# A hybrid decoder layer on eight cores: the first block of w_in taken along with x, own keys and values stored three tiles at once, shared rows for the first dilation of the sample tokens

## The chip, the cores and the metric

The kernel runs on the 8 cores of one Trainium2 chip. Every core runs the same program on its own data and no core waits for another. The metric is the device time of the slowest core in microseconds (us).

Each core has five engines that run their own instruction lists and meet through semaphores: TensorE (PE, matmuls), VectorE (DVE), ScalarE (ACT), GpSimd (POOL) and SyncE (SP). In this kernel SP issues plain transfers and POOL issues the ones that turn f32 in memory into bf16 on chip; both kinds run on the same 16 DMA engines of the core.

## The reference

One layer of a hybrid decoder. Two new prompts of 4096 tokens and 32 sample sequences of 4 new tokens share the weights:

```python
h = rmsnorm(x, attn_norm_w)
proj = h @ w_in                       # GLA q, k, v, gate, low-rank gate; attention q, k, v
gla_o = gla_chunked(gq, gk, gv, log_a, s0)
outs, lses = ...                      # dilated window attention, (window, dilation) = (128,1) (512,4) (2048,16)
att_o = combine_dilations(outs, lses)
x = x + concat(gla_part, att_part) @ w_out
y = x + square(relu(rmsnorm(x) @ w_up)) @ w_down
```

The new attention keys and values are outputs too. A sample token i (0 to 3) attends, for a dilation D, to the 129 rows `2048 + i - D*j`, j = 0 to 128, of a buffer that holds 2048 cached rows followed by the new rows. For D = 1 the rows j = 1 to 128 of token i are the cache rows from 1920 + i on, and the last i of them are new rows.

## The kernel before, in words

**Tiling.** A core owns 1024 prompt tokens and 16 sample tokens (4 sequences), 1040 columns in all. x comes transposed, as 16 chunks `kc` of 128 features by 1024 tokens (512 KB each, f32). Before its own tokens it works through the three 1024-token spans in front of them ("norms" n = 1, 2, 3) for the GLA state and for older keys and values; n = 0 is the own span.

**Order.** `STEPS` is one list of steps, built by `all_steps`, and each engine's front function walks it and does its share of each step. The first stage is the norm of the own span: `("nx", 0, kc)` for kc = 0 to 15, `("nr", 0)`, `("nc", 0)`. The next holds the own projections: `("ov", which, c, ti)` is one tile of 128 tokens by 256 columns of own keys (`which` 0) or values (1), c = 0 to 3, ti = 0 to 8 (ti 8 is the 16 sample tokens), so 8 blocks of 9 tiles; the steps of the next norm are spread through it. Then come the stages of the spans n = 1 to 3, with 48 sample units `("su", k)` spread through them, then the own GLA stage, attention, w_out, the MLP and the last norm.

**Norm of the own span.** SP loads chunk kc into one of four buffers `xc` (`sp_x`, L1780; from the fifth on it waits until the buffer was read by ACT and DVE). ACT squares it (L893), PE sums the squares with an all-ones matrix (`pe_ssq`, L480, two matmuls of 512 columns), DVE multiplies it by the norm weight into `hb` (L1222). ACT turns the sums into the row `rB` (L906 to L912), PE turns that row into a column (L504, f32), and ACT copies it to `rcol`. The scale of the norm is applied when a tile leaves PSUM, so `hb` needs only x. DVE and ACT also take the 16 sample columns `xs_all` at kc = 0 (L1225, L896).

**Constants.** SP issues `nw`, three chunks of x, then seven small constants that end with `sbias`, then `xs_all`, then the fourth chunk. PE, ACT and DVE start with a wait for all constants up to `sbias`.

**Weights.** w_in comes in 64 blocks through three buffers `wblk`. `pool_w` (L1576) issues a block two ahead of the one that PE is at, and waits till the third-last was read. At the start it issues three at once.

**Own keys and values.** `pe_tm` (L538) does one tile as 16 matmuls of 256 columns, into the next of five PSUM banks. ACT takes it out into `kout` (L945, three buffers of one tile), DVE copies it as bf16 into `vst` (L1243), SP stores it (L1802, L1804, 128 KB each), and ACT may write the buffer again when the store has landed, three tiles later.

**Sample units.** 48 units: 4 sequences by 4 tokens by 3 dilations, the dilation running fastest, so that unit k uses the buffers `Kt[k % 3]` and `Vt[k % 3]` and the first dilation always has buffer 0. `pool_rows` (L1613 to L1618) loads the 128 rows of each. DVE adds the bias of the unit from `sbias`, one row of biases for each dilation.

## Time and profile before

| | us |
|---|---|
| median of 3 runs | 2439.15 |
| lowest and highest | 2438.80 and 2439.51 |
| the profiled execution | 2440.98 |
| its span, core 1 (the slowest) | 2439.5 |

The span is the time from the first to the last instruction of the slowest core; the profiled execution's time has 1.5 us around it. PE is busy for 2249.0 us, 92% of the span, with 16384 matmuls; PEld is its weight load, which runs beside it. DVE is busy for 807.5 us, ACT for 599.4 us, POOL for 366.9 us. So the time is that of PE's work plus its gaps: what counts is where PE idles or runs at the lower clock, and what ends each gap.

### The profile page before, as it was taken

How to read it: one execution, taken by the hardware profiler on the slowest of the kernel's cores; microseconds unless marked ns; L12 is line 12 of the kernel's file. 1: busy time of each engine (PE TensorE's matmuls, PEld its weight loads, DVE VectorE, ACT ScalarE, POOL GpSimd, SP SyncE). 2: the span in 40 equal slices, each digit the busy share in tenths (PEclk: the TensorE clock that was granted, in tenths of full speed). 3: DMA queues.
4: the chain of work that ended last, by engine and by line, in shares of the span. 5: the costliest groups of instructions: out<-in, count | busy, mean ns of one | idle time of the engine just before them, and what ended most of it. 6: DMA issues, size and time to landing. Idle time of an engine off the chain costs nothing.

```text
span 2439.5 us, 42937 instructions; the slowest of 8 cores (2419.2 to 2439.5 us)
## 1 busy us (share of the span) xinstructions
PE 2249.0 (92%) x16384; PEld 1547.8 (63%) x16384; DVE 807.5 (33%) x1372; ACT 599.4 (25%) x1165; POOL 366.9 (15%) x501
## 2 busy tenths in 40 slices
PE   2999999999999998886688799999999999999997
PEld 0776566676677675563566466666666666666666
DVE  1122243533344313333233312333332324232336
ACT  2222053333222124445244212101101010101014
POOL 0000111221122002122344553000000000000000
PEclk8999999999999998896788799999999999999999
DMA  8577487999799752313552283633525151625303
GB/s 208 136 196 183 106 182 158 170 188 187 149 181 185 145 100 53 70 36 104 133 128 61 57 185 78 130 70 70 93 46 105 35 104 36 124 46 108 64 24 141
DMA packets 115419, 279.07 MB, mean 114 GB/s; under 512 B 12266, under 2 KB 61546, under 8 KB 104196
## 3 DMA queue, kind: packets, MB, share of 16 engines
q0 software_dynamic: 36800, 161.76, 38.1%
q1 hardware_dynamic: 78420, 114.57, 16.3%
q8 instruction: 136, 2.23, 0.4%
q14 instruction: 63, 0.52, 0.1%
HBM read 403.66 MB, written 34.38 MB: 180 GB/s over the span
## 4 chain that ended last, share of the span: by engine, by line
PE 82%; DMA 8%; issue 3%; ACT 2%; DVE 2%; SPq 2%; POOL 1%; DVEq 0%; ACTq 0%; POOLq 0%
PE ps L833 19%; PE ps L857 18%; PE ps L538 16%; PE ps L526 14%; PE ps L800 4%; PE ps L731 2%; DMA wblk_n<-wflat 2%; PE ps L749 2%; DMA v_own<-kout_k 2%; PE ps L600 1%; DMA k_own<-kout_k 1%; PE ps L762 1%; DMA sbias_c<-sbias 1%; DMA xres_o<-xT 1%; DMA xc_n<-xT 1%
## 5 line engine op out<-in xcount | busy, mean ns | idle before, releaser
L538 PE MATMUL ps<-wblk_n,hb_n 128*128 128x256 bf16 (+1 forms) x4288 | 489.9, 274 | 14.1 <-ACT kout_k L945 10.6
L538 PEld LDWEIGHTS ps<-wblk_n,hb_n 128*128 128x128 bf16 (+1 forms) x4288 | 415.5, 98 | 78.6 <-issue 20.8
L857 PE MATMUL ps<-HT_m,wd_m 128*128 128x348 bf16 (+3 forms) x3072 | 453.9, 310 | 0.3 <-ACT HT_m L1180 0.3
L833 PE MATMUL ps<-hb_n,wu_m 128*128 128x348 bf16 (+1 forms) x3072 | 452.7, 310 | 0.0
L526 PE MATMUL ps<-hb_n,wblk_n 128*128 128x512 bf16 (+4 forms) x2192 | 413.3, 349 | 0.0
L857 PEld LDWEIGHTS ps<-HT_m,wd_m 128*128 128x128 bf16 x3072 | 300.1, 98 | 151.6 <-issue 1.0
L833 PEld LDWEIGHTS ps<-hb_n,wu_m 128*128 128x128 bf16 x3072 | 300.2, 98 | 151.3 <-issue 0.2
L526 PEld LDWEIGHTS ps<-hb_n,wblk_n 128*128 128x128 bf16 (+1 forms) x2192 | 215.1, 99 | 187.4 <-issue 14.8
L1180 ACT ACTIVATE HT_m<-rl_m 128x348 bf16<-128x348 f32 (+1 forms) x192 | 94.4, 492 | 751.4 <-DVE rl_m L1517 751.4
L1537 DVE TENSOR_TENSOR x1T_o<-x1T_o,ps 128x348 f32<-128x348 f32 (+3 forms) x384 | 196.0, 515 | 238.2 <-PE ps L857 238.2
L1517 DVE SCALAR_TENSOR_TENSOR rl_m<-ps,rB_n 128x348 f32<-128x348 f32 (+1 forms) x192 | 99.7, 519 | 354.2 <-PE ps L833 354.2
L731 PE MATMUL ps<-aqT_a,akT_a 128*128 128x128 bf16 (+3 forms) x448 | 73.9, 308 | 26.9 <-DVE Sout_g L1436 17.4
L800 PE MATMUL ps<-AT_t,wblk_n 128*128 128x348 bf16 (+1 forms) x576 | 88.2, 313 | 3.1 <-DVE x1T_o L1504 3.1
L480 PE MATMUL ps<-sqb_n,onesb_c 128*128 128x512 bf16 x128 | 43.9, 429 | 47.0 <-ACT sqb_n L893 46.9
L1291 DVE TENSOR_TENSOR prod_s<-Kt_s,qb_s 128x1024 f32<-128x1024 bf16 x48 | 58.7, 1223 | 79.6 <-DMA Kt_s<-ck 66.7
L1576 POOL DMA_DIRECT2D wblk_n<-wflat x68 | 38.9, 573 | 304.4 <-PE ps L526 144.2
L731 PEld LDWEIGHTS ps<-aqT_a,akT_a 128*128 128x128 bf16 (+1 forms) x448 | 55.1, 162 | 45.0 <-issue 40.0
L1004 ACT ACTIVATE gv_g<-ps,rsq_c 128x256 bf16<-128x256 f32 x96 | 45.0, 472 | 157.2 <-PE ps L538 156.9
L1123 ACT ACTIVATE et_a<-ps 128x512 f32<-128x512 f32 (+1 forms) x96 | 55.8, 594 | 109.6 <-PE ps L731 108.5
L749 PE MATMUL ps<-ptl_a,vg_a 64*128 64x32 bf16 (+3 forms) x736 | 63.8, 243 | 19.1 <-DVE attf_a L1459 13.2
L1012 ACT ACTIVATE vst_s<-ps,rcol_c 128x256 bf16<-128x256 f32 x64 | 30.3, 474 | 201.0 <-PE ps L538 201.0
L800 PEld LDWEIGHTS ps<-AT_t,wblk_n 128*128 128x128 bf16 x576 | 56.7, 99 | 32.4 <-issue 3.4
(203 smaller groups left out, 1731.2 us busy)
## 6 DMA issues: line engine op xcount, KB each, us to landing
wblk_n<-wflat POOLq DMA_DIRECT2D x52, 1024.0 KB, 12.2
xc_n<-xT SPq DMA_DIRECT2D x80, 512.0 KB, 10.6
wu_m<-wu_flat POOLq DMA_DIRECT2D x16, 2048.0 KB, 12.9
wd_m<-w_down POOLq DMA_DIRECT2D x16, 2048.0 KB, 24.2
Kt_s<-ck POOLq DMA_DIRECT2D x32, 256.0 KB, 13.8
Vt_s<-cv POOLq DMA_DIRECT2D x32, 256.0 KB, 12.4
xres_o<-xT SPq DMA_DIRECT2D x16, 512.0 KB, 6.6
y_own<-ytok_f SPq DMA_DIRECT2D x8, 1024.0 KB, 3.9
```

The lines of the kernel that those rows point to most:

```text
L526: ins = e.o.matmul(ps[0:m, 0:nc_], lhsT=wv[:, kc, wc:wc + m], rhs=hb[n % 2][:, kc, c0:c0 + nc_], start=kc == 0, stop=kc == 15)
L538: ins = e.o.matmul(ps[0:m, 0:ncols], lhsT=hb[n % 2][:, kc, t0:t0 + m], rhs=wv[:, kc, 0:ncols], start=kc == 0, stop=kc == 15)
L731: ins = e.o.matmul(ps[0:nk, c0:c0 + nq], lhsT=k[:, k0:k0 + (nk - 1) * kst + 1:kst], rhs=aqT[:, h, q0:q0 + (nq - 1) * qst + 1:qst], start=T ...
L749: e.o.matmul(PS.f32("aN", h, hf)[:, o:o + (nc_ - 1) * ost + 1:ost], lhsT=v[0:nk, t, e0:e0 + 128], rhs=P[0:nk, c0:c0 + nc_], start=first an ...
L800: ins = e.o.matmul(PS.f32("wo", dc, p)[:, 0:n], lhsT=w[:, ac, dc % 2 * 128:dc % 2 * 128 + 128], rhs=AT[:, ac, c0:c0 + n], start=ac == 0, s ...
L833: ins = e.o.matmul(ps[:, 0:n], lhsT=ub[:, kc, fc * 128:(fc + 1) * 128], rhs=hT[:, kc, c0:c0 + n], start=kc == 0, stop=kc == 15)
L857: ins = e.o.matmul(ps[:, 0:n], lhsT=wd[g % 2][:, fc, dc * 128:(dc + 1) * 128], rhs=HT[g % 2][:, fc, c0:c0 + n], start=f8 == 0, stop=f8 == 7)
L1123: e.o.activation(out=et[u % 4][0:n, :], in_=PS.f32("aS", h, i)[0:n, :], func=AF.Exp, scale=SCALE).then_inc(*S["et"].hit(h, i))
L1180: e.o.activation(out=HT[g % 2][:, fc, c0:c0 + n], in_=rl[k % 3][:, 0:n], func=AF.Square).then_inc(*S["hb"].hit(g, fc, p))
L1291: e.o.tensor_mul(out=prod[:], in0=Kt[k % 3][:], in1=qb[tok % 2][:]).then_inc(*S["kq"].hit(k))
L1517: e.o.scalar_tensor_tensor(out=rl[k % 3][:, 0:n], in0=PS.f32("up", g, fc, p)[:, 0:n], scalar=0.0, in1=frB[:, c0:c0 + n], op0=ALU.max, op1= ...
L1537: e.o.tensor_add(out=x1T[:, dc, c0:c0 + n], in0=x1T[:, dc, c0:c0 + n], in1=PS.f32("dn", g, dc, p)[:, 0:n]).then_inc(*S["x2"].hit(g, dc, p))
```

## The change

It has three parts.

1. **The start.** The new function `pe_first` does the first block of own keys (c = 0, all 9 tiles) one chunk kc at a time, right behind `pe_ssq` of that chunk. Its nine tiles stand side by side in five PSUM banks, two to a bank, and are finished by chunk 15. Banks 5 to 7 hold the sums of squares and the column. At the start POOL issues one block of weights only; the second is issued after DVE's step for chunk 9 and the third after that for chunk 13. SP issues `onesb` right behind the first chunk of x. The engines no longer wait for all constants: DVE waits for `nw`, PE for `onesb`, ACT for none, and the steps that use the others wait there.
2. **The stores.** `kout` becomes three buffers of three tiles (9 KB a partition instead of 3). Tiles 0 to 2 of a block go to buffer 0, 3 to 5 to buffer 1, 6 to 8 to buffer 2, and one transfer stores three tiles (384 KB; in buffer 2 two tiles and the sample rows). ACT waits for the store of the same buffer of the block before. The larger buffers lie over more of the arrays of the sample units, so `staged` waits for all these stores ahead of the first unit.
3. **The sample units of the first dilation.** For i = 0 all 128 cache rows are loaded in one transfer. For i = 1 to 3 the rows stay in the buffer and only the new row i - 1 is written over row i - 1. The bias table has one row of biases for each i of the first dilation.

```diff
+    def pe_first(e, kc):
+        if kc == 0:
+            for b in range(5):
+                PS.take(e, ("first", b), S["kout"].at(0, 0, min(2 * b + 1, 8)))
+                ...
+        wv = wblk[0][:, 0:4096].rearrange("p (kc n) -> p kc n", kc=16)
+        e.wait_ge(*S["d_w0"].at(0))
+        pe_hT(e, 0, kc)
+        for ti in range(9):
+            m, last = 128 if ti < 8 else 16, ti % 2 == 1 or ti == 8
+            ins = e.o.matmul(PS.f32("okv", 0, 0, ti)[0:m, ti % 2 * 256:ti % 2 * 256 + 256], lhsT=hb[0][:, kc, ti * 128:ti * 128 + m], rhs=wv[:, kc, :],
+                             start=kc == 0 and ti % 2 == 0, stop=kc == 15 and last)
...
-                i = (which * 4 + c) * 9 + ti
-                if i >= 3:
-                    e.wait_ge(*S[f"d_ko{i % 3}"].at(i - 3))
+                q, m = ti // 3, 128 if ti < 8 else 16
+                if which or c:
+                    pw, pc = (which, c - 1) if c else (0, 3)
+                    e.wait_ge(*S[f"d_ko{q}"].at(pw, pc))
+                    e.wait_ge(*S["kbf"].at(pw, pc, min(3 * q + 2, 7)))
...
+            if kind == "nx" and n == 0 and st[2] in (9, 13):
+                e.wait_ge(*S["hx"].at(0, st[2]))
+                pool_w(e, ("okv", 0, 0), (st[2] - 5) // 4)
...
-        if D == 1:
-            e.o.dma_start(out=t[0:112, :], in_=cache[j, r0:r0 + 112, :]).then_inc(*sem.hit(k))
-            e.o.dma_start(out=t[112:128 - i, :], in_=cache[j, r0 + 112:r0 + 128 - i, :]).then_inc(*sem.hit(k))
-            if i:
-                e.o.dma_start(out=t[128 - i:128, :], in_=new[4 * j:4 * j + i, :]).then_inc(*sem.hit(k))
+        if D > 1:
+            e.o.dma_start(out=t[:, :], in_=cache[j, r0:r0 + 127 * D + 1:D, :]).then_inc(*sem.hit(k))
+        elif i == 0:
+            e.o.dma_start(out=t[:, :], in_=cache[j, r0:r0 + 128, :]).then_inc(*sem.hit(k))
         else:
-            e.o.dma_start(out=t[:, :], in_=cache[j, r0:r0 + 127 * D + 1:D, :]).then_inc(*sem.hit(k))
+            e.o.dma_start(out=t[i - 1:i, :], in_=new[4 * j + i - 1:4 * j + i, :]).then_inc(*sem.hit(k))
...
-        e.wait_ge(*S["d_consts"].at(7))
+        e.wait_ge(*S["d_ones"].at())
```

How this stands on the engines, first on PE from its first instruction, before. The names: `sqb_n` squares of x, `onesb_c` the all-ones matrix, `hb_n` the weighted x, `wblk_n` a block of w_in, `rB_n` the row of norm factors.

```order
L480 MATMUL ps<-sqb_n,onesb_c 128x512 x32
L497 MATMUL ps<-sqs_c,onesb_c 128x16 x16
L504 MATMUL ps<-identf_c,rB_n 128x1 x8
L504 MATMUL ps<-identf_c,rB_n 16x1
L538 MATMUL ps<-wblk_n,hb_n 128x256 x128
L538 MATMUL ps<-wblk_n,hb_n 16x256 x16
```

And on PE in the kernel after, the last two chunks of x and what follows them:

```order
L480 MATMUL ps<-sqb_n,onesb_c 128x512 x2
L495 MATMUL ps<-wblk_n,hb_n 128x256 x8
L495 MATMUL ps<-wblk_n,hb_n 16x256
L480 MATMUL ps<-sqb_n,onesb_c 128x512 x2
L519 MATMUL ps<-sqs_c,onesb_c 128x16 x16
L495 MATMUL ps<-wblk_n,hb_n 128x256 x8
L495 MATMUL ps<-wblk_n,hb_n 16x256
L529 MATMUL ps<-identf_c,rB_n 128x1 x8
L529 MATMUL ps<-identf_c,rB_n 16x1
L563 MATMUL ps<-wblk_n,hb_n 128x256 x16
```

The 144 matmuls of the first block have moved from behind the column (L504) to between the sums of squares, nine behind each pair; what follows the column is now the second block.

On SP, the start of its list before:

```order
L1911 DMA nw_c<-nw 128x58
L1780 DMA xc_n<-xT 128x1024 x3
L1915 DMA identf_c<-identf 128x128
L1915 DMA identb_c<-identb 128x128
L1915 DMA onesb_c<-onesb 128x128
L1915 DMA Uf_c<-U 128x128
L1915 DMA Ub_g<-Ub 16x16
L1916 DMA wgk_g<-wgk 17x512
L1917 DMA sbias_c<-sbias 128x24
L1919 DMA xs_all_c<-xsT 128x16x16
L1780 DMA xc_n<-xT 128x1024
L1780 DMA xc_n<-xT 128x1024 [waits sq,hx] x15
```

After, of the same place:

```order
L1952 DMA nw_c<-nw 128x58
L1818 DMA xc_n<-xT 128x1024
L1954 DMA onesb_c<-onesb 128x128
L1818 DMA xc_n<-xT 128x1024 x2
L1958 DMA identf_c<-identf 128x128
```

Only `onesb` has moved up; `xs_all` and the fourth chunk of x still stand behind all the constants.

On POOL, loads of rows for the sample units k = 3 (first dilation, i = 1) and its neighbours, before (`Kt_s`, `Vt_s` the buffers, `ck`, `cv` the cache, `k_s`, `v_s` the new rows):

```order
L1613 DMA Kt_s<-ck 112x1024 [waits kq]
L1614 DMA Kt_s<-ck 15x1024
L1616 DMA Kt_s<-k_s 1x16x64
L1576 DMA wblk_n<-wflat 128x2048 [waits full]
L1576 DMA wblk_n<-wflat 128x4096 [waits full]
L1613 DMA Vt_s<-cv 112x1024 [waits full]
L1614 DMA Vt_s<-cv 15x1024
L1616 DMA Vt_s<-v_s 1x16x64
```

And after:

```order
L1656 DMA Kt_s<-k_s 1x16x64 [waits kq]
L1613 DMA wblk_n<-wflat 128x2048 [waits full]
L1613 DMA wblk_n<-wflat 128x4096 [waits full]
L1656 DMA Vt_s<-v_s 1x16x64 [waits full]
```

The two weight blocks stand between the same two waits, with four transfers fewer around them.

## Rows read from the trace of the kernel before

**Rows 1.** Cores: span from first to last instruction, mean granted TensorE clock

```profile
core 1: 2439.5 us, clock 0.951
...
core 7: 2436.7 us, clock 0.953
```

**Rows 2.** Chain that ended last, from the start: start, us, what

```profile
8.39 23.37 DMA sbias_c<-sbias
...
69.15 19.17 PE ps L538 x160
```

**Rows 3.** Timeline to 90 us: start, us, engine, line, operation, [idle before, releaser]

```profile
8.81 8.52 SPq L1919 DMA_DIRECT2D xs_all_c<-xsT  x1
...
60.07 0.75 DVE L1222 TENSOR_SCALAR hb_n<-xc_n,nw_c 128x1024 bf16<-128x1024 f32 x1 [1.32 <-DMA xc_n<-xT]
...
65.47 3.68 PE L504 MATMUL ps<-identf_c,rB_n 1*128 1x1 f32 x18 [2.73 <-ACT rB_n L912]
...
74.23 0.47 ACT L945 ACTIVATE kout_k<-ps,rcol_c 128x256 f32<-128x256 f32 x1 [1.22 <-PE ps L538]
...
75.98 0.47 ACT L945 ACTIVATE kout_k<-ps,rcol_c 128x256 f32<-128x256 f32 x1 [1.27 <-PE ps L538]
...
88.15 0.59 PE L480 MATMUL ps<-sqb_n,onesb_c 128*128 128x512 bf16 x2
```

**Rows 4.** Windows: busy us (count) of PE, PEld, DVE, ACT, POOL; PEclk, DMA share, GB/s

```profile
32.00:62.00 30.00, 15.02 (x32) 2.31 (x33) 12.20 (x17) 18.34 (x18) 0.00 (x0) 0.65 0.87 260
...
70.00:72.00 2.00, 2.00 (x11) 1.42 (x10) 0.00 (x0) 0.00 (x0) 0.00 (x0) 0.51 0.03 8
72.00:74.00 2.00, 2.00 (x21) 1.79 (x19) 0.29 (x1) 0.47 (x1) 0.00 (x0) 1.00 0.03 9
```

**Rows 5.** DMA queues, 0 to 6, then 12 to 18 us: packets, MB, share of 16 engines

```profile
q0 software_dynamic: 7, 0.06, 7.4%
...
q0 software_dynamic: 110, 0.77, 79.5%
q1 hardware_dynamic: 108, 0.38, 23.1%
```

**Rows 6.** The same for 30 to 32 us, then for 42 to 62 us

```profile
q1 hardware_dynamic: 1806, 0.22, 105.6%
...
q1 hardware_dynamic: 1594, 5.81, 93.8%
```

**Rows 7.** Landing of the chunks of x, to 70 us

```profile
DMA to landing us min/median/max: 3.5/6.7/22.4
```

**Rows 8.** Waits, 88 to 230 us: total us, times, longest us

```profile
ACT kout_k L945 <- DMA v_own<-kout_k: 46.0, 15, 8.4
...
ACT kout_k L945 <- DMA k_own<-kout_k: 40.7, 15, 8.8
...
PE ps L538 <- ACT kout_k L945: 10.6, 7, 4.1
```

**Rows 9.** Landing of the stores out of kout, 60 to 230 us

```profile
DMA to landing us min/median/max: 1.4/3.8/12.8
```

**Rows 10.** Timeline of PE in the stage of own keys and values

```profile
166.05 8.90 PE L538 MATMUL ps<-wblk_n,hb_n 128*128 128x256 bf16 x80
...
196.63 7.94 PE L538 MATMUL ps<-wblk_n,hb_n 128*128 128x256 bf16 x48 [4.13 <-ACT kout_k L945]
...
221.29 2.53 PE L526 MATMUL ps<-hb_n,wblk_n 128*128 128x348 bf16 x16
```

**Rows 11.** Waits of PE, 290 to 860 us, and the window 290 to 850 us

```profile
PE ps L538 <- DMA wblk_n<-wflat: 3.4, 2, 1.7
...
290.00:850.00 560.00, 556.59 (x4208) 380.64 (x4209) 232.06 (x291) 165.13 (x326) 104.57 (x189) 0.99 0.89 169
```

**Rows 12.** DMA queue of POOL over the span; loads of 112 rows

```profile
q0 software_dynamic: 36800, 161.76, 38.1%
...
Kt_s<-ck POOLq DMA_DIRECT2D x16, 224.0 KB, 10.5
```

More of the change, by code:

```diff
@@ L407, in _build @@
     Vt = [A2s.alloc("Vt0", [128, 1024], BF16)]
-    kout = Arena(nc, A2s.off, "k").alloc("kout", [128, 256], F32, 3)
+    kout = Arena(nc, A2s.off, "k").alloc("kout", [128, 3, 256], F32, 3)
     Vt += [A2s.alloc(f"Vt{i}", [128, 1024], BF16) for i in (1, 2)]
@@ L481, in pe_ssq @@
         ins.then_inc(*S["full"].hit("ssq", n, kc))
+    def pe_first(e, kc):
+        if kc == 0:
+            for b in range(5):
+                PS.take(e, ("first", b), S["kout"].at(0, 0, min(2 * b + 1, 8)))
+                for ti in range(2 * b, min(2 * b + 2, 9)):
+                    PS.of[("okv", 0, 0, ti)] = PS.of[("first", b)]
+        wv = wblk[0][:, 0:4096].rearrange("p (kc n) -> p kc n", kc=16)
[5 more added lines that the diff above has]
+                             start=kc == 0 and ti % 2 == 0, stop=kc == 15 and last)
+            if kc == 15 and last:
+                ins.then_inc(*S["full"].hit("okv", 0, 0, ti))
+                if ti % 2:
+                    S["full"].also("okv", 0, 0, ti - 1)
+        S["full"].also("load", 0)
     def pe_norm_step(e, st):
@@ L493, in pe_norm_step @@
             if own:
-                ps = PS.take(e, ("ssqs", n), S["rln"].at(n, 2))
+                ps = PS.take(e, ("ssqs", n), S["rln"].at(n, 2), fixed=7)
                 e.wait_ge(*S["sqs"].at(n))
@@ L498, in pe_norm_step @@
                 ins.then_inc(*S["full"].hit("ssqs", n))
+            if n == 0:
+                pe_first(e, 15)
         else:
-            ps = PS.take(e, ("rc", n), S["rcol"].at(n))
+            ps = PS.take(e, ("rc", n), S["rcol"].at(n), fixed=None if n else 7)
             e.wait_ge(*S["rB"].at(n))
+            e.wait_ge(*S["d_consts"].at("all"))
             for ti in range(9 if own else 8):
@@ L1242, in dve_front @@
                     vst_free(e, i)
-                    e.o.tensor_copy(out=vst[i % 2][:, ti, :], in_=kout[(i * 9 + ti) % 3][:, :]).then_inc(*S["kbf"].hit(which, c, ti))
+                    e.o.tensor_copy(out=vst[i % 2][:, ti, :], in_=kout[ti // 3][:, ti % 3, :]).then_inc(*S["kbf"].hit(which, c, ti))
             elif kind == "kt":
@@ L1268, in dve_front, with staged @@
                 dve_group_step(e, n, n - 1, st)
+    def staged(e):
+        for q in range(3):
+            e.wait_ge(*S[f"d_ko{q}"].at(1, 3))
+        e.wait_ge(*S["kbf"].at(1, 3, 7))
+        e.wait_ge(*S["kvs"].at(1, 3, 8))
     def dve_self(e, part):
@@ L1296, in dve_unit @@
             e.wait_ge(*S["p8"].at(k - 2))
-        e.wait_ge(*S["d_consts"].at(8))
-        e.o.scalar_tensor_tensor(out=s9[k % 2][:], in0=s8[k % 2][:], scalar=SCALE, in1=sbias[:, di * 8:(di + 1) * 8],
+        e.wait_ge(*S["d_consts"].at("all"))
+        e.o.scalar_tensor_tensor(out=s9[k % 2][:], in0=s8[k % 2][:], scalar=SCALE, in1=sbias[:, (di + 3 if di else i) * 8:(di + 4 if di else i + 1) * 8],
                                  op0=ALU.mult, op1=ALU.add).then_inc(*S["s9"].hit(k))
@@ L1566, in _build, with pool_w @@
     issued = [0]
-    def pool_w(e, load):
-        while issued[0] <= min(WINDEX[load] + 2, len(WPLAN) - 1):
+    def pool_w(e, load, ahead=2):
+        while issued[0] <= min(WINDEX[load] + ahead, len(WPLAN) - 1):
             i = issued[0]
@@ L1585, in pool_front @@
                 if ti == 8:
[L1586 removed]
                     e.wait_ge(*S["kout"].at(which, c, 8))
[L1588 removed]
+                    e.o.tensor_copy(out=(ks_s, vs_s)[which][:, c * 256:(c + 1) * 256], in_=kout[2][0:16, 2, :]).then_inc(*S["kvs"].hit(which, c, 8))
             elif kind == "oq":
@@ L1592, in pool_front @@
                 if st[1]:
-                    for c in range(8):
-                        e.wait_ge(*S[f"d_ko{(c * 9 + 8) % 3}"].at(c * 9 + 8))
+                    staged(e)
                     pool_keys(e, 0)
@@ L1910, in sync_program @@
         e = Eng(o)
-        e.o.dma_start(out=nw[:], in_=nw_d).then_inc(*S["d_consts"].hit(0))
-        for i in range(3):
+        e.o.dma_start(out=nw[:], in_=nw_d).then_inc(*S["d_nw"].hit())
+        sp_x(e, 0)
+        e.o.dma_start(out=onesb[:], in_=onesb_d).then_inc(*S["d_ones"].hit())
+        for i in range(1, 3):
             sp_x(e, i)
-        for i, (dst, src) in enumerate(((identf, identf_d), (identb, identb_d), (onesb, onesb_d), (Uf, U_d), (Ub, Ub_d))):
-            e.o.dma_start(out=dst[:], in_=src).then_inc(*S["d_consts"].hit(1 + i))
-        e.o.dma_start(out=wgk[0:17, :], in_=wgk_d).then_inc(*S["d_consts"].hit(6))
-        e.o.dma_start(out=sbias[:], in_=sbias_d).then_inc(*S["d_consts"].hit(7))
-        S["d_consts"].also(8)
+        for i, (dst, src) in enumerate(((identf, identf_d), (identb, identb_d), (Uf, U_d), (Ub, Ub_d))):
+            e.o.dma_start(out=dst[:], in_=src).then_inc(*S["d_consts"].hit(i))
+        e.o.dma_start(out=wgk[0:17, :], in_=wgk_d).then_inc(*S["d_consts"].hit(4))
+        e.o.dma_start(out=sbias[:], in_=sbias_d).then_inc(*S["d_consts"].hit("all"))
         e.o.dma_start(out=xs_all[:], in_=xsT.rearrange("(kc p) n -> p kc n", p=128)).then_inc(*S["d_xs"].hit())
@@ L1984, in _consts @@
     m = np.arange(128)
-    sb = np.zeros((128, 3, 8), np.float32)
-    for di, D in enumerate((1, 4, 16)):
-        sb[:, di, :] = -slopes[None, :] * (D * (128 - m))[:, None]
-    c["sbias"] = sb.reshape(128, 24)
+    sb = np.zeros((128, 6, 8), np.float32)
+    for i in range(4):
+        sb[:, i, :] = -slopes[None, :] * np.where(m < i, i - m, 128 + i - m)[:, None]
+    for di, D in ((1, 4), (2, 16)):
+        sb[:, di + 3, :] = -slopes[None, :] * (D * (128 - m))[:, None]
+    c["sbias"] = sb.reshape(128, 48)
     return c
```

45 lines of the change are left out of this document (25 added, 20 removed).

## The prediction, made before the changed kernel ran

> **What bounds the kernel now.** I read the cores first: two slow ones end within 3 us of each other, each on its own die [rows 1], so a gain has to come on all of them, and all of them run the edited stages alike. Then the chain that ended last, from its start [rows 2]. It names three stretches. To 31.8 us nothing computes: the chain waits for `sbias`, a small constant that was issued at 8.39 us and landed 23.37 us later. Up to 60 us DVE and ACT wait for chunks of x, as the one before the last matmuls did [rows 3]. Then comes the column and, from 69.15 us, 19.17 us of PE on the first block and the start of the second. The timeline [rows 3] gives the joints: the last chunk of x is taken up at 60.07, the column (L504) starts at 65.47 and takes 3.68, and the first block ends at 88.15, where the sums of squares of the next norm begin. Up to there PE does 15 us of work between 32 and 62 us [rows 4] and nothing before. The third thing is the stage of own keys and values from 88.15 to 221.29 us [rows 3, 10]: there PE waits 10.6 us in 7 gaps for ACT to empty a bank, and ACT waits 46.0 + 40.7 us for stores out of `kout` [rows 8]. Last, the sample stages: PE idles 3.4 us of 560, for weights, and the DMA engines are 0.89 busy [rows 11].
>
> **The start, part by part.** *When PE can begin.* After the change PE needs chunk 0, `onesb`, the first weight block and, through `hx(0, "s")`, the sample columns `xs_all`. Before, the three weight blocks took 79.5% of the DMA engines against 23.1% for the queue of x [rows 5]; that is why the constants landed so late. With one block instead of three that ends early: 110 packets in 6 us are 54.5 ns a packet, and a block of 1 MB is 144 of them, 7.9 us. Its transfer starts at about 6 us (7 packets had moved by then, of a load issued at 1.65), so it lands near 15 us. What is then left of chunks 0 to 2 and of the constants is some 0.7 MB, 2.4 us at the pace of 42 to 62 us (5.81 MB in 20 us [rows 6]), to 17.4 us. SP is busy issuing `xs_all` until 8.81 + 8.52 = 17.33 us [rows 3], and its 2048 packets take 2.4 us at the pace of 30 to 32 us (1806 in 2 us [rows 6]). So they land at about 20 us, and with the last of the queue I take 20.7 us. The earliest possible is 19.3, the latest 32, where `sbias` landed before.
>
> *When the last chunk lands.* Chunk 3 is issued at 17.4, chunk 4 right behind it, since chunk 0 was long read. Chunk 5 waits for ACT's square of chunk 1 (about 22.4 us) and lands 3.5 us later at best [rows 7], 26 us. From there a chunk (0.524 MB) takes 1.80 us at 5.81 MB in 20 us [rows 6], and chunk 15 would land at 26 + 10 x 1.80 = 44; I add 0.5 for the first steps, in which PE is slow, to 44.5. But the second weight block is issued after chunk 9 (34 us), and comes into the middle of the rest. By the split of [rows 5], in its 7.9 us the queue of x moves 108 packets for its 110, so some 140 packets or about 1.1 chunks (128 packets each) where it would have moved 4.4. That costs 6 us: chunk 15 lands at 50.5. The third block is issued after chunk 13 (47.5), and the first load had moved 7 packets 4 us after its issue [rows 5], so I let it miss the stream. Bounds: 44.5 if neither block costs anything, 56.5 if both cost 6.
>
> *What follows the last chunk.* Before, 65.47 - 60.07 = 5.4 us to the column. Then 3.68 us for it, 0.3 us for the copy. A new wait comes behind: the second block needs bank 0, which holds tiles 0 and 1, and ACT needs 2 x 0.6 us to take them out (an eviction is 0.47 [rows 3]). That makes 10.6 us, and 61.1. PE's nine matmuls for chunk 15 (9 x 109 ns = 1.0 us; 1.75 us for 16 is the distance of two evictions [rows 3]) fit under ACT's 3 us for the row. The other tiles leave at 1.2 us a bank of two, against PE's 1.75 us a tile, so ACT stays ahead. Before, the second block began at 88.15. **Gain 88.15 - 61.1 = 27 us**, of which I take off 1 us: in the 8 us with one chunk PE starves and may fall to its low level (1.2 GHz), from which the first tile of a block costs 1.7 us more. Term: **26 us**.
>
> Of the clock, the rows show both levels. In 32 to 62 us, with PE half busy, the granted clock is 0.65 on average, and after the column it rises between 70 and 74 us, from 0.51 to 1.00, in the midst of unbroken work that began at 65.47 [rows 4]. After the change a chunk is 0.43 + 9 x 0.109 = 1.4 us of work at 2.4 GHz in 1.8 us, and 2.8 us at 1.2 GHz. So at the low level PE falls behind the stream, works without a gap, and by [rows 4] is let up again within 6.5 us. I expect it high for most of the stream.
>
> The Trainium skill says otherwise for such a loop (TensorE: Matmul & The Clock Gate, HAM oscillation: how this bites in real kernels): where the matmuls of a step are shorter than the wait for the transfer of the next, every step begins at the low clock again. By that the stream would be bound by PE; it is the first rival below. The rows of 32 to 62 us agree with it, those of 70 to 74 us speak against it for steps that fill more than their slot.
>
> **The stores.** Before, a store must land within three tiles (5.2 us); the median is 3.8 us and the worst 12.8 [rows 9]. After, ACT comes back to a buffer six tiles, 10.5 us, after its store was issued, and PE has five banks, so ACT may be another 7 us late before PE stops. Beyond 17.5 us no landing was seen. The bytes are the same and a store is three times as long, some 0.9 us more at 288 GB/s. So the 10.6 us of gaps go. With them goes their aftermath: behind the gap of 4.13 us, 48 matmuls took 7.94 us, where 80 took 8.90 at the high level [rows 10], so 2.6 us more than the 5.3 they should. Together 13.2 us; I leave 1.2 us for a late store behind a weight block. Term: **12 us**, bounds 8 and 13.2. Queued behind ACT's new wait are its squares of the next norm and the tiles after; SP's stores stand behind loads of x as before.
>
> **The sample units.** Of 16 loads of 112 rows for the keys [rows 12] and 16 like them for the values, 24 go, with the small ones beside them. POOL's queue moves 161.76 MB in 38.1% of the span, 5.75 us a MB, so 24 x 0.23 MB and the rests, 6.3 MB, are 36 us of DMA time out of about 500. PE's gaps for weights are 3.4 us in all [rows 11]; that is all that can be had, as PE is busy otherwise. The one-row transfers start behind the same waits. The order on POOL shows four issues fewer for such a unit. `staged` waits for stores that end some 50 us before the first unit: nothing. The loss side, if a late row holds PE, is at most the like of the 3.4. Term: **3 us**, bounds -2 and 4.
>
> **Sum.** 26 + 12 + 3 = 41 us. Against the profiled execution, 2440.98 - 41 = 2400; the median of the runs is 1.8 us below that execution, so 2439.15 - 41 = **2398 us**. Nothing behind 222 us works to a fixed time, so what is won ahead stays won.
>
> **The rivals.**
> - *The low clock holds through the stream.* Then PE sets the pace: 16 x 2.8 = 45 us from 20.7, the last sum of squares at 63.6 us, 3.1 to the row, 3.68 for the column, 1.5, and the first tile 1.7 dearer: 73.6, a gain of 14.5, and 14.5 + 12 + 3 = 29.5 gives 2409.6. For it: the rows of 32 to 62 us. Against: those of 70 to 74.
> - *Both late weight blocks fall into the stream*, if a load of POOL starts sooner than the first one did: chunk 15 at 56.5, gain 20 instead of 26, 2404.
> - *The stores stay too slow for ACT*: they queue behind chunks of x and a weight block that holds 79.5% of the engines for 7.9 us. Then part two gives nothing, 2410.
> - *The start doesn't move*, that is, the change doesn't do what it says: `xs_all` still gates the first nine matmuls, and were it to land at 32 us again, the chunks would be paced as before and only the overlap of the first block stays, 88.15 - 71 = 17 us less 1.5: 2408.5.
> - *Slower.* One mechanism: a store of three tiles that lands later than its slack of 17.5 us stops PE each time. There are 21 reuses. The other two parts give 29 us, so it decides from 29 / 21 = 1.4 us beyond the slack, a usual landing of 18.9 us. At 20.5 us it takes 63 us, and the time would be 2439 - 29 + 63 = 2473. The worst landing seen, 12.8 us, is far from that.
>
> **How the numbers follow.** Forecast 0.66 (own range 2391 to 2405), low clock 0.12, both blocks 0.10, slow stores 0.04, no earlier start 0.05, slower 0.02, and 0.01 that several of these leave nothing. A measurement of this kernel can tell 0.2%, 5 us, from no change; all cases but the last two lie beyond it on the fast side: faster 0.97, same 0.01, slower 0.02. The range goes from 2389 (start 32, stores 13, samples 4) to 2411, which takes in the four rivals on the fast side; it leaves out their sums.
>
> **What would show it.** In the profile after, the first matmuls should stand near 21 us, DVE's chunk 15 at 50 us, the second block at 61 us, and the stage of own keys and values should lose its gaps, with waits of ACT for stores of a few us. The granted clock between 25 and 50 us tells the first rival, the start of the two late weight blocks the second. First matmuls near 32 us, a granted clock at 0.5 all through, or waits of PE for `kout` of several us in this stage would each prove a term wrong.

## The result, and the profile after

The changed kernel took 2405.28 and 2400.82 us. Against the kernel before, run in turn with it, that is a ratio of 0.9854, with a 95% interval from 0.9830 to 0.9878. On the 2439 us of before it is about 2403 us, so 36 us faster (30 to 41). The forecast was 2398, with a range from 2389 to 2411. Two further runs, of 2436.78 and 2468.47 us, had one die at a lower granted clock and are left out of the ratio, as cores 4 and 5, slowed alike, are left out of the column "behind it" in the rows filler and changed_again of the table below.

The profiled execution is the one of 2405.28 us. Its cores:

```profile
core 1: 2403.7 us, clock 0.953
...
core 3: 2389.9 us, clock 0.960
...
core 7: 2401.2 us, clock 0.955
```

Core 1 is the slowest again, as in [rows 1], so the two traces can be laid side by side. Its start, from the timeline (start, us, engine, line, operation, and in brackets the idle time before it and what ended that):

```profile
9.68 2.68 SPq L1961 DMA_DIRECT2D xs_all_c<-xsT  x1
...
21.01 0.43 DVE L1253 TENSOR_TENSOR hb_n<-xs_all_c,nw_c 128x256 bf16<-128x256 f32 x1 [12.05 <-DMA xs_all_c<-xsT]
...
21.58 2.18 PE L495 MATMUL ps<-wblk_n,hb_n 128*128 128x256 bf16 x9 [4.29 <-DVE hb_n L1253]
...
26.57 0.60 PE L480 MATMUL ps<-sqb_n,onesb_c 128*128 128x512 bf16 x2
...
37.26 1.05 POOL L1613 DMA_DIRECT2D wblk_n<-wflat  x1 [33.05 <-DVE hb_n L1250]
...
41.23 0.75 DVE L1250 TENSOR_SCALAR hb_n<-xc_n,nw_c 128x1024 bf16<-128x1024 f32 x1 [0.49 <-DMA xc_n<-xT]
...
42.83 0.60 PE L480 MATMUL ps<-sqb_n,onesb_c 128*128 128x512 bf16 x2
...
51.20 0.75 DVE L1250 TENSOR_SCALAR hb_n<-xc_n,nw_c 128x1024 bf16<-128x1024 f32 x1 [9.22 <-DMA xc_n<-xT]
...
52.45 1.01 PE L480 MATMUL ps<-sqb_n,onesb_c 128*128 128x512 bf16 x2 [7.93 <-ACT sqb_n L919]
...
53.73 0.76 DVE L1250 TENSOR_SCALAR hb_n<-xc_n,nw_c 128x1024 bf16<-128x1024 f32 x1 [0.52 <-DMA xc_n<-xT]
...
57.81 0.61 PE L480 MATMUL ps<-sqb_n,onesb_c 128*128 128x512 bf16 x2
...
61.35 2.04 PE L529 MATMUL ps<-identf_c,rB_n 1*128 1x1 f32 x18 [1.46 <-ACT rB_n L938]
...
64.89 3.57 PE L563 MATMUL ps<-wblk_n,hb_n 128*128 128x256 bf16 x16 [1.49 <-ACT kout_k L974]
```

These rows answer to [rows 3]. The first matmuls of the block stand at 21.58, behind the sample columns, as forecast. Up to chunk 12 (taken up at 41.23) x comes at its pace, a chunk each 1.86 us from chunk 5 on. PE is behind it and never waits: the nine matmuls of each of the first two chunks took 2.18 and 2.12 us, which is slow (though the granted clock given for 20 to 30 us is 1.00), those of each later one up to chunk 12 took 1.24, and from chunk 2 (26.57) to chunk 12 (42.83) PE begins a chunk each 1.63 us with no gap between them. Up to chunk 8 it is ACT that waits for PE before it squares the next chunk, and only from chunk 9 on for x. Then nothing lands for DVE for 9.22 us and PE stands for 7.93 us. Chunks 13, 14 and 15 are taken up within 2.5 us, the last at 53.73. From there it takes 7.6 us to the column, where it was 5.4 before: chunk 13's matmuls begin at 53.25, and the sums of squares of chunk 15 stand behind them at 57.81. The second block begins at 64.89; before it was 88.15.

The DMA queues at the start of that gap (42 to 44 us), and over most of it (42 to 50 us): packets, MB, share of the 16 engines.

```profile
q0 software_dynamic: 34, 0.28, 95.2%
q1 hardware_dynamic: 16, 0.06, 8.5%
...
q0 software_dynamic: 115, 0.88, 72.3%
q1 hardware_dynamic: 146, 0.56, 24.9%
```

q0 carries the second weight block, issued at 37.26, and q1 the chunks of x. The windows of core 1 around it (columns as in [rows 4]: PE, PEld, DVE, ACT, POOL, granted clock, DMA share, GB/s):

```profile
30.00:40.00 10.00, 10.00 (x69) 6.03 (x68) 3.25 (x6) 5.29 (x5) 1.05 (x1) 1.00 0.92 284
46.00:48.00 2.00, 0.00 (x0) 0.00 (x0) 0.00 (x0) 0.00 (x0) 0.00 (x0) 0.70 1.04 184
48.00:56.00 8.00, 3.56 (x13) 1.72 (x14) 2.26 (x3) 3.17 (x3) 0.83 (x1) 0.50 0.89 252
64.00:70.00 6.00, 5.11 (x23) 3.37 (x24) 3.77 (x11) 5.39 (x12) 0.91 (x2) 0.50 0.68 231
```

From 30 to 40 us PE is busy all the time and at its high level (1.00). In the gap the granted clock falls to 0.50, and again behind the column: from 64 to 70 us it is 0.50 although PE works.

PE then goes on (timeline of PE, then the first work of the next stage):

```profile
68.25 1.06 PE L480 MATMUL ps<-sqb_n,onesb_c 128*128 128x512 bf16 x2
69.11 9.68 PE L563 MATMUL ps<-wblk_n,hb_n 128*128 128x256 bf16 x80
...
188.35 2.53 PE L551 MATMUL ps<-hb_n,wblk_n 128*128 128x348 bf16 x16
```

The last row answers to 221.29 in [rows 10]: 32.9 us were won up to there. Behind it lie 2215.35 us of span, where it was 2218.2, so another 2.9. That is 35.8 us of span in all.

The waits in the stage of own keys and values (62 to 189 us) and then those of PE from 290 to 860 us; total us, times, longest:

```profile
ACT kout_k L974 <- PE ps L563: 77.2, 62, 2.4
...
PE ps L563 <- ACT kout_k L974: 1.5, 1, 1.5
...
PE ps L563 <- ACT gv_g L1033: 0.5, 1, 0.5
```

They answer to [rows 8] and [rows 11]. On core 1 ACT no longer waits for any store (86.7 us before) and waits for PE instead; on the others it still waits for stores, up to 11.9 us on core 4, and PE does not feel it. PE's 10.6 us in 7 gaps are gone, and the one wait left is the new one for bank 0. PE's waits for weights are gone too. The landing of the stores after their issue is, on core 1, hardly another than in [rows 9]; on the other cores the median is 4.3 to 6.1 us and the worst 15.0 (before, 3.3 to 4.3 on all cores, and 12.8):

```profile
DMA to landing us min/median/max: 1.9/3.5/10.4
```

And the queue of POOL over the span, which was 161.76 MB [rows 12]:

```profile
q0 software_dynamic: 32832, 155.51, 37.8%
```

### The profile page after: what moved, and what is told of

The parts are those of the page before. It is cut to its first block, busy times and chain, and to the rows that moved or that the text cites. A ratio compares the mean times of both kernels' runs of the same rounds, so it can differ in the third digit from the quotient of the medians.

```text
span 2403.7 us, 42696 instructions; the slowest of 8 cores (2389.9 to 2403.7 us)
## 1 busy us (share of the span) xinstructions
PE 2246.2 (93%) x16384; PEld 1549.7 (64%) x16384; DVE 813.7 (34%) x1372; ACT 600.2 (25%) x1165; POOL 336.7 (14%) x445
## 4 chain that ended last, share of the span: by engine, by line
PE 87%; DMA 4%; DVE 2%; issue 2%; ACT 2%; SPq 1%; POOL 1%; DVEq 0%; ACTq 0%; POOLq 0%
PE ps L563 19%; PE ps L859 19%; PE ps L883 19%; PE ps L551 16%; PE ps L826 3%; PE ps L757 2%; DMA xres_o<-xT 2%; PE ps L775 2%; PE ps L626 1%; PE ps L480 1%; PE ps L788 1%; DMA xc_n<-xT 1%; PE ps L781 1%; SPq L1948 0%; DMA xs_all_c<-xsT 0%
## 5 line engine op out<-in xcount | busy, mean ns | idle before, releaser
L563 PE MATMUL ps<-wblk_n,hb_n 128*128 128x256 bf16 (+1 forms) x4144 | 472.0, 273 | 2.0 <-ACT kout_k L974 1.5
L563 PEld LDWEIGHTS ps<-wblk_n,hb_n 128*128 128x128 bf16 (+1 forms) x4144 | 401.5, 98 | 62.4 <-issue 7.1
L551 PE MATMUL ps<-hb_n,wblk_n 128*128 128x512 bf16 (+4 forms) x2192 | 410.6, 347 | 0.0
L551 PEld LDWEIGHTS ps<-hb_n,wblk_n 128*128 128x128 bf16 (+1 forms) x2192 | 214.2, 99 | 185.6 <-issue 12.9
L1486 DVE TENSOR_TENSOR ptl_a<-et_a,amask_a 128x512 bf16<-128x512 f32 (+1 forms) x48 | 42.8, 894 | 114.5 <-ACT et_a L1152 98.2
L1328 DVE TENSOR_TENSOR prod_s<-Kt_s,qb_s 128x1024 f32<-128x1024 bf16 x48 | 58.7, 1223 | 44.9 <-DMA Kt_s<-ck 38.2
```

What stands on the lines that cost most here:

```text
L551: ins = e.o.matmul(ps[0:m, 0:nc_], lhsT=wv[:, kc, wc:wc + m], rhs=hb[n % 2][:, kc, c0:c0 + nc_], start=kc == 0, stop=kc == 15)
L563: ins = e.o.matmul(ps[0:m, 0:ncols], lhsT=hb[n % 2][:, kc, t0:t0 + m], rhs=wv[:, kc, 0:ncols], start=kc == 0, stop=kc == 15)
L1328: e.o.tensor_mul(out=prod[:], in0=Kt[k % 3][:], in1=qb[tok % 2][:]).then_inc(*S["kq"].hit(k))
```

## The experiments

In the table are means over the eight cores of each profiled execution: when DVE takes up chunk 15, when the second block of own keys begins, when the stage behind own keys and values begins (PE L551 in the kernel after), what lies behind that, PE's waits in the stage, and its waits for weights from 290 to 870 us. Single cores differ from the mean by a few us. The ratio is to the kernel before measured beside it on the same chip.

| kernel | chunk 15 | 2nd block | next stage | behind it | PE waits | for weights | ratio (95%) |
|---|---|---|---|---|---|---|---|
| before | 58.8 | 86.9 | 219.3 | 2211.4 | 10.2 | 1.5 | |
| after | 52.4 | 62.8 | 185.4 | 2211.2 | 1.6 | 0.0 | 0.9854 (0.9830 to 0.9878) |
| start_only | 52.0 | 62.7 | 207.2 | 2213.4 | 16.7 | 1.0 | 0.9937 (0.9914 to 0.9960) |
| stores_only | 59.1 | 87.2 | 206.6 | 2214.2 | 0.1 | 5.3 | 0.9954 (0.9940 to 0.9968) |
| samples_only | 59.0 | 87.1 | 220.5 | 2211.0 | 10.7 | 0.0 | 0.9984 (0.9970 to 0.9998) |
| weights_late | 45.6 | 57.9 | 187.1 | 2210.2 | 9.5 | 0.2 | 0.9833 (0.9805 to 0.9862) |
| weights_after_15 | 44.9 | 57.3 | 185.5 | 2211.3 | 8.3 | 0.0 | 0.9854 (0.9839 to 0.9870) |
| weights_late_filler | 45.5 | 57.4 | 186.2 | 2211.4 | 7.1 | 0.0 | 0.9857 (0.9841 to 0.9873) |
| all_three_edits | 44.8 | 57.7 | 185.9 | 2209.7 | 7.9 | 0.0 | 0.9870 (0.9845 to 0.9895) |
| filler | 53.1 | 63.2 | 184.7 | 2209.0 | 0.2 | 0.0 | 0.9838 (0.9779 to 0.9898) |
| samples_columns_first | 52.7 | 62.9 | 185.8 | 2210.4 | 1.6 | 0.0 | 0.9845 (0.9791 to 0.9899) |
| nine_single_buffers | 51.8 | 61.6 | 184.4 | 2210.4 | 1.6 | 0.0 | 0.9849 (0.9774 to 0.9924) |
| changed_again | 51.8 | 62.1 | 184.7 | 2209.8 | 1.6 | 0.0 | 0.9853 (0.9810 to 0.9897) |
| changed_third | 52.8 | 62.9 | 185.5 | 2210.4 | 1.6 | 0.0 | 0.9855 (0.9836 to 0.9874) |

(For the three kernels without the new start, the second block is the start of the first plus 19.1 us, its time in [rows 2]. "Behind it" has a standard deviation of some 3 to 9 us from core to core in one execution, and its mean differs by about 1 us between executions of the same kernel.)

### One part at a time

The three parts, each alone on the kernel before. The start alone is the changed kernel with the other two undone:

```diff
-    kout = Arena(nc, A2s.off, "k").alloc("kout", [128, 3, 256], F32, 3)
+    kout = Arena(nc, A2s.off, "k").alloc("kout", [128, 256], F32, 3)
...
+        if D == 1:
+            e.o.dma_start(out=t[0:112, :], in_=cache[j, r0:r0 + 112, :]).then_inc(*sem.hit(k))
```

> The kernel before with part one alone: the first block follows x, one weight block at the start, waits for single constants. Theory A (the parts are independent and each gains what its own stage lost): 20 us less than before, near 2418; the second block begins at about 65 us as in the kernel with all parts, and in the stage behind it ACT still waits for stores, with some 10 us of gaps on PE. Theory B (the rest of the gain of the full change came from the start too, the larger stores were never the point): 30 us or more less, near 2406, and few gaps in the stage.

The stores alone, on the kernel before:

```diff
-    kout = Arena(nc, A2s.off, "k").alloc("kout", [128, 256], F32, 3)
+    kout = Arena(nc, A2s.off, "k").alloc("kout", [128, 3, 256], F32, 3)
```

> The kernel before with part two alone: three buffers of three tiles, one store for three. Theory A: 12 to 13 us less than before, near 2426; PE has no wait for an eviction in the stage of own keys and values, and that stage takes 120.5 us instead of 133.1. Theory B: 0 to 5 us less, since the gaps only move to another wait (the next norm's chunks of x, or the weights).

The sample units alone, on the kernel before:

```diff
+        elif i == 0:
+            e.o.dma_start(out=t[:, :], in_=cache[j, r0:r0 + 128, :]).then_inc(*sem.hit(k))
+        else:
+            e.o.dma_start(out=t[i - 1:i, :], in_=new[4 * j + i - 1:4 * j + i, :]).then_inc(*sem.hit(k))
```

> The kernel before with part three alone: shared rows of the first dilation. Theory A: 2 to 4 us less than before, near 2436, with PE's waits for weights between 290 and 860 us gone from 3.4 us to below 1. Theory B (those waits have another cause, such as POOL's order, and the 3 us are spread of the runs): waits for weights as before, no difference in time.

By the ratios they give 15, 11 and 4 us of 2439, 30 together, where the whole change gives 36; those intervals are too wide to tell 30 from 36. The positions in the traces tell it: the next stage begins 12.1 us earlier with the start, 12.7 with the stores, and 33.9 with both. With the start alone, theory A was right that gaps stay, and wrong that the parts are independent; the gain is 15 us (10 to 21) by the ratio and 12.1 at the next stage, for the 20 expected. Theory B, 30 us and few gaps, falls. The stores alone and the sample units alone did what their theory A says. The start brings the second block forward by 24.2 us (86.9 to 62.7), and the stage behind it grows from 132.4 to 144.6 us. The waits of PE in it, core 1 of start_only:

```profile
PE ps L563 <- ACT kout_k L972: 10.8, 5, 5.1
PE ps L743 <- ACT kout_k L972: 4.5, 1, 4.5
```

So the start alone gives half of its gain back in the stage of the stores. Of the 12.2 us by which it grows, 5.1 are time in which PE idles. The other 7.1 are longer matmul time (PE busy 129.2 us against 122.1), at a mean granted clock of 0.930 against 0.976. Why ACT waits more for stores of the same depth isn't shown: over the stage the DMA engines are no busier (share 0.74 against 0.76). With deep buffers this doesn't happen (stage 122.7), and so the stores are worth 21.9 us behind the new start and 13 without it. Likewise the stores alone are followed by longer waits for weights, 5.3 us in the mean and up to this, on core 2:

```profile
PE ps L538 <- DMA wblk_n<-wflat: 9.9, 2, 6.4
```

The sample units alone take all waits for weights away (0 on all cores), which is 1.5 us in the mean and 3.4 on cores 1 and 7. In the means of the table nothing else of them shows, and the 4 us of the ratio are barely told from zero. What they can be worth is that these waits stay away when PE arrives sooner: behind the stores alone the waits for weights grew by 3.8 us and "behind it" by 2.8, and with all three parts there is neither. Behind the start alone they did not grow (1.0 us), so the 2.0 us lost there have another cause, or are spread. The samples together with one other part were not run.

### When the weight blocks are issued

```diff
-            if kind == "nx" and n == 0 and st[2] in (9, 13):
+            if kind == "nx" and n == 0 and st[2] in (13, 15):
...
-                pool_w(e, ("okv", 0, 0), (st[2] - 5) // 4)
+                pool_w(e, ("okv", 0, 0), (st[2] - 11) // 2)
```

> The changed kernel with the second weight block issued after chunk 13 and the third after chunk 15, instead of after 9 and 13. Theory A (the 8 to 10 us in which PE starves between chunks 12 and 13 are that weight block, which takes most of the DMA engines): chunk 15 is taken up near 45 us instead of 53.7, no gap above 4 us between chunks, the second block begins near 56, and 6 to 9 us less than the changed kernel. Theory B (the gap is the round trip of the four buffers of x, with the weight block only beside it): the gap stays, and the time is that of the changed kernel. Theory C: the second weight block now lands too late for the second block and gives some of it back, a wait of PE for weights of some us at its start.

Then, in the last group of runs, no block until behind chunk 15. The call that stands there now has no third argument and issues up to two blocks ahead, so it issues the second and the third at once, and not the third later, as the expectation says:

```diff
-            if kind == "nx" and n == 0 and st[2] in (9, 13):
+            if kind == "nx" and n == 0 and st[2] == 15:
```

> The changed kernel, but the second weight block issued behind chunk 15 and the third two blocks ahead of its use, as all later ones. Theory A (the start is bound by transfers in their order: what is issued later lands later): chunk 15 at 43 to 45 us on every core, the wait of PE for the second weight block 7 to 9 us in place of 0 to 5.6, second block at 57 to 61 us, total 0 to 4 us above weights late. Theory B (the weight block moves in whatever time the queue of x leaves, so that the issue hardly matters): second block at 56 to 58 us as in weights late, and the same total or less, as the third block no longer stands before the first stores.

The trace of core 1 shows the two issues together:

```profile
47.12 1.07 POOL L1613 DMA_DIRECT2D wblk_n<-wflat  x2 [42.91 <-DVE hb_n L1250]
```

The gap is the weight block: without it in the stream chunk 15 is taken up at 44.9 us, with it at 52.8 (changed_third, beside it), so it costs 7.9 us in the mean. But the next stage begins at 185.5 in both. What was won at chunk 15 is lost in two waits, of which core 1 of weights_late shows both (timeline of PE):

```profile
49.28 2.31 PE L529 MATMUL ps<-identf_c,rB_n 1*128 1x1 f32 x18 [1.46 <-ACT rB_n L938]
56.94 3.57 PE L563 MATMUL ps<-wblk_n,hb_n 128*128 128x256 bf16 x16 [5.35 <-DMA wblk_n<-wflat]
60.30 0.95 PE L480 MATMUL ps<-sqb_n,onesb_c 128*128 128x512 bf16 x2
61.09 7.15 PE L563 MATMUL ps<-wblk_n,hb_n 128*128 128x256 bf16 x64
71.41 3.48 PE L563 MATMUL ps<-wblk_n,hb_n 128*128 128x256 bf16 x16 [3.17 <-ACT kout_k L974]
```

The second block waits for its weights, and fourteen us later PE waits for ACT once more, each time with a tile at the low clock behind (3.57 and 3.48 for 1.75). ACT in its turn had waited 14.5 us for the first store out of `kout` to land. The DMA engines are full all the while. Windows of core 1, first of changed_third:

```profile
20.00:30.00 10.00, 9.92 (x51) 5.47 (x52) 4.30 (x7) 5.47 (x6) 0.00 (x0) 1.00 0.95 273
...
40.00:50.00 10.00, 3.43 (x23) 1.97 (x23) 1.07 (x2) 1.37 (x2) 0.00 (x0) 0.82 0.98 206
50.00:60.00 10.00, 8.04 (x49) 4.24 (x49) 1.81 (x3) 5.22 (x7) 0.97 (x1) 0.66 0.98 230
60.00:70.00 10.00, 8.21 (x59) 6.68 (x60) 3.97 (x11) 6.41 (x16) 0.92 (x2) 0.83 0.55 151
```

and of weights_after_15:

```profile
40.00:50.00 10.00, 8.34 (x71) 5.13 (x69) 2.34 (x4) 5.76 (x8) 1.07 (x2) 1.00 1.01 264
50.00:60.00 10.00, 4.93 (x27) 4.40 (x28) 3.02 (x9) 4.81 (x13) 0.91 (x2) 0.55 1.02 173
60.00:70.00 10.00, 9.08 (x75) 7.46 (x73) 0.00 (x0) 0.00 (x0) 0.00 (x0) 0.94 1.01 178
```

In both the share is 0.98 or more from 40 to 60 us, and by 60 us the engines of core 1 had moved 13.03 MB in the one and 13.07 in the other. That points to the bytes and not their order as what decides when PE is through; a run with fewer bytes, which would show it, wasn't made. For weights_late both what theory A (the gap is the weight block) and theory C (it is given back) said is there, but not A's 6 to 9 us less. In weights_after_15 PE stands 4.7 us in the mean before the second block (5.1 in weights_late), not the 7 to 9 of its theory A, and begins at 57.3, which fits B; B's reason, a third block out of the way of the first stores, wasn't tested, as the third went with the second. From 50 to 58 us, core 1, the two blocks had the engines nearly for themselves:

```profile
q0 software_dynamic: 169, 1.25, 94.8%
q1 hardware_dynamic: 45, 0.14, 5.4%
```

The ratio of weights_late, 0.9833, came from another group of runs. In the last one, where kernels with late blocks ran beside the changed kernel, none of the three is told from it.

### The low clock behind the column

```diff
+    def pe_fill(e, k):
+        for _ in range(k):
+            e.o.matmul(PS.t[5][:, :], lhsT=onesb[:], rhs=hb[0][:, 0, 0:512], start=True, stop=True)
...
                 pe_first(e, 15)
+                e.wait_ge(*S["rln"].at(0, 0))
+                pe_fill(e, 5)
...
+            if n == 0:
+                pe_fill(e, 5)
```

The second call stands behind the column.

> The changed kernel with 5 extra matmuls of 512 columns behind the last chunk's and 5 behind the column (their result is never read), in the two gaps of 1.5 us in which PE waits. Theory A (the level of TensorE's clock falls in these gaps and the thin matmuls of the column between them, and PE pays for it in the first tile, 3.6 us instead of 1.9, and the matmuls behind): the first tile of the second block takes about 1.9 us, the stage behind the second block's start is 2.9 us shorter, 2 to 3 us less than the changed kernel. Theory B (the level is set by the starving before chunk 13, the gaps do nothing): first tile 3.6 us as before, and no gain, or up to 1 us more since the extra matmuls are in the way.

Beside it ran the changed kernel:

> The changed kernel itself, beside the next three on one chip. All theories: 0.985 of the kernel before, with the second block beginning near 62 to 65 us.

Timeline of PE on core 1 with the filler:

```profile
58.58 2.31 PE L506 MATMUL ps<-hb_n,onesb_c 128*128 128x512 bf16 x5
60.68 2.47 PE L572 MATMUL ps<-wblk_n,hb_n 128*128 128x256 bf16 x16
```

and the windows around it:

```profile
56.00:58.00 2.00, 1.73 (x15) 1.43 (x13) 0.00 (x0) 0.35 (x1) 0.00 (x0) 1.00 0.94 170
58.00:60.00 2.00, 2.00 (x11) 1.13 (x11) 0.30 (x2) 1.17 (x5) 0.00 (x0) 0.60 1.04 186
60.00:62.00 2.00, 2.00 (x10) 1.14 (x8) 1.79 (x5) 2.00 (x5) 0.00 (x0) 0.54 0.80 285
62.00:64.00 2.00, 2.00 (x19) 1.60 (x18) 0.93 (x4) 1.32 (x4) 0.41 (x2) 1.00 0.97 235
```

The clock falls all the same behind the column, with PE busy on both sides of it, but it is back at 62 us. The first tile takes 2.47 instead of 3.57 us (2.7 instead of 3.4 in the mean), and the stage is 1.0 us shorter in the mean (121.5 against 122.5). That lies between the 2.9 us of theory A and none of theory B, and is all that this filler got back: the next stage begins at 184.7 in both kernels. A longer or another filler wasn't tried.

### What opens the stream, and what the stores needed

The sample columns issued right behind `onesb`:

```diff
+        e.o.dma_start(out=xs_all[:], in_=xsT.rearrange("(kc p) n -> p kc n", p=128)).then_inc(*S["d_xs"].hit())
...
-        e.o.dma_start(out=xs_all[:], in_=xsT.rearrange("(kc p) n -> p kc n", p=128)).then_inc(*S["d_xs"].hit())
```

> The changed kernel with the transfer of the 16 sample columns issued right behind the first chunk of x and the ones matrix, ahead of chunks 1 and 2 and all constants. Theory A (the start is bound by the DMA engines, which stand two thirds idle from 18 to 22 us because the four buffers of x are full while everything waits for these columns): first matmuls of the first block near 16 to 18 us instead of 21.6, chunk 15 3 us earlier, 2 to 4 us less in all. Theory B (its 2048 small packets only change places with the chunks, and the second weight block's gap takes the rest): first matmuls earlier, chunk 15 where it was, no gain.

The first matmuls come 4.6 us earlier in the mean (15.6 against 20.2), on core 0 so:

```profile
16.46 2.18 PE L495 MATMUL ps<-wblk_n,hb_n 128*128 128x256 bf16 x9 [0.20 <-DVE hb_n L1253]
19.89 0.59 PE L480 MATMUL ps<-sqb_n,onesb_c 128*128 128x512 bf16 x1 [1.26 <-ACT sqb_n L919]
```

but chunk 15 comes at 52.7, not earlier than in the control (51.8), as theory B said. The transfers that the sample columns passed now end later, and PE waits for chunk 1 instead.

Nine buffers of one tile, stored one by one, in place of three of three tiles, so the same room but stores of 128 KB:

```diff
-    kout = Arena(nc, A2s.off, "k").alloc("kout", [128, 3, 256], F32, 3)
+    kout = Arena(nc, A2s.off, "k").alloc("kout", [128, 256], F32, 9)
```

> The changed kernel with nine buffers of one tile and one store for each tile, as many bytes of buffers as the three of three. Theory A (what the stores gained is depth, nine tiles until a buffer is needed again): no wait of PE for evictions in the stage beyond the first, time within 0.1% of the changed kernel. Theory B (it is the number of transfers: 72 issues on SP instead of 32, each queued behind chunks of x): waits of PE of several us come back and the time rises by 5 us or more.

Stage 122.7 us and 1.6 us of waits, as with stores of three tiles: theory A. What helps is that ACT comes back to a buffer later, not that a store is larger.

### Together

The changed kernel once more, beside weights_after_15 and two combinations:

> The changed kernel once more, as a control beside the three that follow. Ratio to the kernel before 0.985 by both theories, second block at 59 to 68 us, stage of own keys and values 122 to 124 us.

Beside it the late weight blocks and the filler, which are the two diffs above in one kernel:

> The changed kernel with two edits together: the second and third weight blocks issued behind chunks 13 and 15 in place of 9 and 13, and five filler matmuls each behind the matmuls of chunk 15 and behind the column. Theory A (the start is now set by the DMA engines, which have to move x, the sample columns and two weight blocks before the second block can begin; the late weight block brings the second block forward by some 5 us and costs 5 us of stage in later waits): the stage keeps its waits for weights and for the first stores, oq stage starts at 184 to 188 us, total within 2 us of weights late alone, so 4 to 6 us below the changed kernel. Theory B (the longer stage of weights late, 128 to 131 us, was mostly the low clock behind the wait for weights): the filler takes 2 us or more of it away, stage 126 to 128, and 7 us or more below the changed kernel.

The last one has the three edits at once: late weight blocks, filler, sample columns first.

> The changed kernel with the late weight blocks, the filler matmuls and the sample columns issued right behind the first chunk of x. Theory A (DMA engines set the start, so the order of its transfers ahead of chunk 9 moves nothing): same time as late weights with filler, within 2 us. Theory B (the sample columns gate the first matmuls, which set chunk 5 and with it all later ones): first matmuls 2 us or more earlier, chunk 15 at 42 to 43 us instead of 44 to 47, and another 1 to 2 us faster.

Ratios 0.9855, 0.9857 and 0.9870, with the next stage at 185.5, 186.2 and 185.9: in the last two chunk 15 comes 7 to 8 us earlier and the second block 5, but the next stage does not. The first matmuls at 15.3 us in place of 20.4 moved nothing behind them, as theory A of the last run says. The filler doesn't shorten the stage with late blocks by more than 0.4 us (128.8 against 129.2), so theory B there falls. No version beat the changed kernel.

## Why the forecast held, and which step was off

On core 1, 41 us were forecast and 35.8 came. The total held although one step of it failed and others were off, and some terms are near their number by luck. Term by term:

- **First matmuls.** 21 forecast, 21.58 measured; the sample columns were taken up 11.7 us sooner than before (21.01 against 32.68). With one weight block instead of three they landed early, as the prediction reads [rows 5], though no run changed the number of blocks alone. The way there was another, so the number is partly luck: the prediction has SP busy with their issue until 17.33 us as before, but it ended at 12.36, and the issue of chunk 3 behind it held SP until 19.87.
- **The pace of the stream.** The prediction has a chunk each 1.80 us and 1.4 us of work for PE in it. It was 1.86 and 1.63, and PE, which started late and slowly, worked without a gap until chunk 12.
- **The second weight block in the stream: the step that failed.** The prediction let it cost 6 us, with chunk 15 at 50.5. Without the block chunk 15 comes at 44.9 in the mean, near the 44.5 forecast, so it is the block's price that was mis-sized: 7.9 us in the mean, and chunk 15 at 53.7 on core 1. For 10 us, from 40 to 50, the queue of x moved 0.83 MB where it moved 2.92 in the 10 us from 26 on; that alone is 7.2 us. The 79.5% to 23.1% taken from before was near the 72.3% to 24.9% found, but the block held the engines for 10 us and not 7.9.
- **What follows a gap.** The prediction carried the 5.4 us from chunk 15 to the column over. But the last three chunks land almost at once and find PE at its low clock, so it was 7.6. Against that the column took 2.04 instead of 3.68, the granted clock being 1.00 by then. The copy and the bank wait were 1.49 together, as forecast (0.3 and 1.2). In all the second block began 3.8 us later than forecast, at 64.89.
- **The clock toll** was put at 1 us. It was 2.9: the first tile 1.8 over 1.75, then 0.5 in the sums of squares (1.06 against 0.59) and 0.8 in the 80 matmuls (9.68 against 8.90, [rows 10]), less 0.2 of overlap. So the start term is 88.15 - 64.89 - 2.9 = 20.3 us and not 26.
- **Stores.** 133.1 us of stage became 123.5, of which 2.9 is the toll above: 12.6 us, forecast 12. The size agrees, but the terms were added as if each stood alone, and they don't: in the mean the stores are worth 21.9 us behind the new start, of which about 12 undo what that start brings about.
- **Samples.** 2.9 us behind the stage on core 1, forecast 3. This is luck: in the mean over the cores "behind it" changed by 0.2 us, the same core gave 2211.4 us with the samples alone and 2215.35 with all parts, and what went for certain are the waits for weights, 3.4 us on core 1 and 1.5 in the mean.

The rivals. *Low clock through the stream* fell: from chunk 2 to chunk 12 the matmuls ran at the high level. But PE never waited there, so steps with short waits between them, which this rival is about, didn't come to be, and nothing here shows what the clock would do in them. It did fall in the one gap of 7.93 us. There the trace agrees with the rule of the Trainium skill (TensorE: Matmul & The Clock Gate, HAM oscillation: how this bites in real kernels), that a step which waits longer for its transfer than its matmuls take begins at the low clock: 7.93 us of waiting, 1.63 us of work, and a granted clock of 0.50 from 48 us on. *Both blocks in the stream* didn't come: the third was issued at 52.50, when all of x was under way. *Slow stores* didn't come, but its price was wrong. It was 2410, and what it describes, the new start with stores that are too slow, is start_only: some 15 us faster than before and not 26. With 3 us for the samples it would have been 2421, outside the range. *The start doesn't move* and *slower* are excluded by the rows above; the worst landing of a store was 10.4 us on core 1 and 15.0 on core 4, against 17.5 of slack.

What stays open: why the second weight block held the engines for 10 us where [rows 5] give 7.9. From 20 to 60 us the DMA engines are nearly full (share 0.94 on core 1), so the next gain at the start would have to come from fewer bytes before the second block; moving fewer wasn't tried. It would soon meet PE, which takes 1.63 us a chunk where x takes 1.86.

## What to carry to other kernels

When an edit lets the tensor engine start sooner, look at which queue it now arrives at sooner: half of the start's gain would have been lost where the stores have buffers three tiles deep, and the second part of the change was worth 1.7 times as much behind the first as alone. With the DMA engines full, three other orders of the transfers moved the waits here and didn't shorten them; test such an order by following a point behind both waits (here the start of the next stage) and not the first landing. Price a transfer in the middle of a stream by the whole time for which it holds the engines, and add what the starved engine needs to catch up at its low clock.
